# Hybrid decoder step: many small reorderings, transposed sample rows, and cache-tile stores issued from ScalarE's queue

**Profiler page.** The page is one execution under the profiler, slowest core; times in us unless marked ns, Lnnn a source line. Parts: engine busy times, 40 slices in busy tenths (PEclk is TensorE's granted clock), DMA queues, the critical chain, the costliest instruction groups (busy, mean ns, idle before and its releaser), DMA issues.

```text
span 1244.3 us, 24255 instructions; the slowest of 8 cores (1230.7 to 1244.3 us)
## 1 busy us (share of the span) xinstructions
PE 1055.3 (85%) x8646; PEld 691.8 (56%) x8728; DVE 492.6 (40%) x930; ACT 417.5 (34%) x855; POOL 198.5 (16%) x351
## 2 busy tenths in 40 slices
PE   1886977988999789988998899978587998999896
PEld 0665534766577657665676657764354543444342
DVE  2444221543345333623254334433123356565433
ACT  3546222432444234422343244423222311544111
POOL 1004220024001420023002400142010011101000
PEclk9998997998999999988999899989888898999998
DMA  9889998799888987789679896998958575778842
GB/s 238 233 206 248 195 200 213 198 222 226 209 253 223 264 207 218 213 219 228 169 212 239 224 223 194 217 245 214 221 131 207 148 145 114 156 197 205 241 155 72
DMA packets 148521, 253.28 MB, mean 204 GB/s; under 512 B 18066, under 2 KB 117490, under 8 KB 144131
## 3 DMA queue, kind: packets, MB, share of 16 engines
q0 software_dynamic: 32080, 108.07, 41.3%
q1 hardware_dynamic: 102467, 128.56, 36.1%
q10 hardware_dynamic: 13856, 15.09, 3.9%
HBM read 215.74 MB, written 122.07 MB: 271 GB/s over the span
## 4 chain that ended last, share of the span: by engine, by line
PE 61%; DMA 14%; SPq 6%; issue 6%; ACT 6%; DVE 6%; ACTq 0%; DVEq 0%; POOLq 0%; POOL 0%
PE bank L1267 20%; PE bank L1264 18%; PE bank L1460 7%; DMA kvs<-kv 5%; PE bank L1392 5%; SPq L1220 4%; DMA xt<-xo 3%; PE bank L1466 3%; PE bank L1312 2%; DMA lmt<-lm 2%; DMA kvo<-st 2%; DVE ad L1734 1%; ACT st L1495 1%; DMA kv<-ckv 1%; DMA xt<-xc 1%
## 5 line engine op out<-in xcount | busy, mean ns | idle before, releaser
L1267 PE MATMUL bank<-hTo,wbf 128*128 128x512 bf16 (+1 forms) x1685 | 277.9, 314 | 16.6 <-DVE sg L1623 5.6
L1264 PE MATMUL bank<-wbf,hTo 128*128 128x256 bf16 (+1 forms) x1728 | 212.6, 286 | 4.7 <-ACT st L1495 4.6
L1267 PEld LDWEIGHTS bank<-hTo,wbf 128*128 128x128 bf16 x1728 | 128.3, 98 | 144.9 <-issue 27.9
L1264 PEld LDWEIGHTS bank<-wbf,hTo 128*128 128x128 bf16 (+1 forms) x1728 | 174.1, 102 | 37.0 <-issue 6.9
L1875 POOL DMA_DIRECT2D kvs<-ckv x96 | 53.6, 559 | 559.8 <-PE bank L1267 262.2
L1561 ACT ACTIVATE Pt<-bank 128x512 bf16<-128x512 f32 (+2 forms) x132 | 73.6, 559 | 147.4 <-DVE bank L1723 142.9
L1723 DVE SCALAR_TENSOR_TENSOR bank<-bank,Tt 128x512 f32<-128x512 f32 (+2 forms) x132 | 85.0, 650 | 77.6 <-PE bank L1288 42.3
L1264 PE MATMUL bank<-wbf,hTc 128*128 128x256 bf16 x768 | 93.0, 282 | 5.1 <-ACT Vn L1501 5.1
L1267 PE MATMUL bank<-hTc,wbf 128*128 128x512 bf16 x362 | 85.1, 387 | 6.1 <-ACT kT L1553 3.3
L1264 PEld LDWEIGHTS bank<-wbf,hTc 128*128 128x128 bf16 x768 | 76.6, 101 | 17.4 <-issue 6.1
L1734 DVE RECIPROCAL ad<-ad 128x256 f32<-128x256 f32 x48 | 83.7, 1743 | 0.0
(11 more groups left out here) (159 smaller groups left out, 1292.3 us busy)
## 6 DMA issues: line engine op xcount, KB each, us to landing
kvs<-ckv POOLq DMA_DIRECT2D x96, 576.0 KB, 8.4
wbf<-win POOLq DMA_DIRECT2D x60, 512.0 KB, 10.7
kv<-ckv SPq DMA_DIRECT2D x96, 256.0 KB, 5.3
kvs<-kv SPq DMA_DIRECT2D x96, 256.0 KB, 9.1
kv<-ckv SPq DMA_DIRECT2D x144, 128.0 KB, 5.6
kvo<-st ACTq DMA_DIRECT2D x48, 256.0 KB, 7.1
kvs<-kv SPq DMA_DIRECT2D x96, 128.0 KB, 5.0
V<-Vn POOLq DMA_DIRECT2D x168, 64.0 KB, 6.2
```

Source lines behind the costliest of these rows:

```text
L1264: ins = h.matmul(bk(s.b)[0:n, dst:dst + 256], src[:, k, t0:t0 + n], wbf[w.j][:, k, :], start=(k == 0), stop=(k == 15), skip_group_check=many)
L1267: ins = h.matmul(bk(s.b)[:, dst:dst + n], wbf[w.j][:, k, coff:coff + 128], src[:, k, t0:t0 + n], start=(k == 0), stop=(k == 15), skip_grou ...
```

**Old kernel.**

| | before |
| --- | --- |
| time, median of 2 runs | 1247.78 us (1246.82 to 1248.74) |
| the profiled execution's own time | 1245.9 us |
| span of its slowest core | 1244.3 us (cores 1230.7 to 1244.3) |
| TensorE busy | 1055.3 us, 85% |
| VectorE, ScalarE, GpSimd busy | 492.6, 417.5, 198.5 us |
| DMA moved | 253.28 MB, mean 204 GB/s |
| issues of cache-tile stores on SyncE's queue | 288 (96 of 256 KB, 96 of 128 KB, 48 of 64 KB, 48 of 60 KB) |
| issues of cache-tile loads on SyncE's queue | 240 |

**Reference program.**

```python
h = rms_norm(x, norm_pre)                       # D_MODEL 2048
z = einsum('btd,de->bte', h, w_in)              # q | k | v | gate_attn | conv a | conv b | gate_conv
# attention: 12 heads x 128, patterns (window, dilation) (128,1), (512,4), (2048,16),
# relative bias on all logits, the three results merged by their softmax denominators;
# samples attend to cache_kv (2048 rows per stream) and to their new rows
u = c_a * sigmoid(c_b)                          # conv branch, 512 channels, the last 30 u cached
c = depthwise_causal_conv(u_pad, conv_dw_w, conv_dw_b)          # width 31
c = silu(layer_norm(c, conv_ln_g, conv_ln_b))
c = einsum('btc,ce->bte', c, conv_pw_w) + conv_pw_b
mix = concat([att * silu(g_att), c * silu(g_conv)])
y = einsum('bte,ed->btd', mix, w_out)
return x + rms_norm(y, norm_post), new_conv, new_kv   # new_kv of samples: cache shifted by 4 rows
```

**Change tried.** The stores of the cache tiles go out on ScalarE's queue, at the place of the same step in its order, ahead of the casts. The 16 sample rows of the output are computed as columns (the weights stationary, 16 columns moving, 256 matmuls), copied to SBUF and transposed back into rows. The broadcast of the pre-norm row is made on chip from one row by a matmul with ones, in place of a DMA of 1 MB. The conv cache rows have two buffers, and their loads are issued ahead. The weaving counts columns of products in place of steps, and the cache steps of a pair spread over its whole length, those of the last pair partly into the gate products. The copies from DRAM to DRAM go at half the rate in the first stage and faster at the end. The diagonal matrices are built earlier, the pointwise products of the later rows stand later, the first products and the normalisation steps stand in another order, and the first weights wait for other tiles of x.

```diff
+    nprow = tile("nprow", 2048, at=78848)
...
-    ccr = tile("ccr", 512, at=o_hc + 24576).rearrange("p (b c) -> p b c", b=4)
+    ccr = [tile(f"ccr{i}", 512, at=o_hc + 24576 + 4096 * i).rearrange("p (b c) -> p b c", b=4) for i in range(2)]
...
-    Dg = [tile(f"Dg{i}", 31 * 128, BF16, at=a).rearrange("p (k c) -> p k c", k=31) for i, a in enumerate((16640, 34496, 82432, 90368))]
+    Dg = [tile(f"Dg{i}", 31 * 128, BF16, at=a).rearrange("p (k c) -> p k c", k=31) for i, a in enumerate((34496, 82432, 16640, 90368))]
...
+    yT = tile("yT", 256, at=60416)
...
-        for n, f in enumerate(main):
+        total = sum(c for _, c in main)
+        spent = 0
+        for f, c in main:
             f()
-            due = [(n + 1) * len(side) // len(main) for side in sides]
+            spent += c
+            due = []
+            for side, lo, hi in sides:
+                part = (spent / total - lo) / (hi - lo)
+                due.append(len(side) if part > 0.9999 else max(0, int(part * len(side))))
             while any(a < d for a, d in zip(at, due)):
-                for i, side in enumerate(sides):
+                for i, (side, _, _) in enumerate(sides):
                     if at[i] < due[i]:
                         side[at[i]]()
                         at[i] += 1
+        return at
...
+    setup.id, setup.cp, setup.np = d_id.next(), d_cp.next(), d_gbc.next()
+    setup.ones = p_set.next()
     setup.p = p_set.next()
+    setup.gb = [pe_cp.next() for _ in range(4)]
     setup.pe = pe_cp.next()
+    setup.gbc = [(a_hT.next(), v_hT.next()) for _ in range(2)]
...
-            w = add("w", j=j, u=u, need=need, land=((), ((d_xt[0].sem, 16),), ((d_xt[2].sem, 16),))[len(U)] if len(U) < 3 else ())
+            w = add("w", j=j, u=u, need=need, land=(((d_xt[0].sem, 16),), ((d_xt[1].sem, 16),), ((d_xt[3].sem, 16),))[len(U)] if len(U) < 3 else ())
...
-        return [VO(p, 0), VO(p, 1), VO(p, 2), BW(p, 2), VO(p, 3), VC(p, 3), BW(p, 3), VC(p, 2), VC(p, 1), BW(p, 1),
-                VC(p, 0, True), BW(p, 0)]
+        return (long(VO(p, 0), VO(p, 1), VO(p, 2)) + short(BW(p, 2), 0) + long(VO(p, 3), VC(p, 3)) + short(BW(p, 3), 0)
+                + long(VC(p, 2), VC(p, 1)) + short(BW(p, 1), 0) + long(VC(p, 0, True)) + short(BW(p, 0), 0))
...
-    fill = {1: [KO(0, 0)], 2: [VO(0, 0)], 3: [KO(0, 1), Q(0, 0), KT(0, 0)], 4: [VO(0, 1), Q(1, 0)], 5: [KO(0, 2), VO(0, 2)],
+    fill = {0: [KO(0, 0)], 1: [VO(0, 0)], 3: [KO(0, 1), Q(0, 0), KT(0, 0)], 4: [VO(0, 1), Q(1, 0)], 5: [KO(0, 2)], 6: [VO(0, 2)],
             7: [KO(0, 3), VO(0, 3), Q(0, 1), KT(0, 1)], 8: [Q(1, 1), BW(0, 2)], 9: [QS(0), BW(0, 3)], 10: [VC(0, 0)], 11: [KVS(0)],
             12: [VC(0, 1), KC(0, 0)], 13: [KC(1, 0), BW(0, 0)], 14: [VC(0, 2), KS(0)], 16: [KC(0, 1)]}
     for it in range(NT + 3):
         if it == 8:
-            copy_rate(7000)
+            copy_rate(14000)
+        if 0 <= it - 2 < NT:
+            x3(it - 2)
         if it < NT:
             x1(it)
         if 0 <= it - 1 < NT:
             x2(it - 1)
-        if 0 <= it - 2 < NT:
-            x3(it - 2)
...
+        last = None
         for b in range(4):
             for u in range(2):
-                def first(b=b, u=u):
+                def first(b=b, u=u, last=last):
                     stores(b, u)()
+                    if last:
+                        last()
                     casts(b, u)()
-                out += [first, trans(b, u), score(b, u), value(b, u)]
-        return out
+                out += [first, trans(b, u), score(b, u)]
+                last = value(b, u)
+        return out + [last]
...
+        def ccr_load(cc):
+            def f():
+                s = CR[cc] = add("ccrload", cc=cc, i=cc % 2, after=ccr_free[cc % 2] + hTc_free)
+                s.load = d_ccr[cc % 2].next()
+            return f
+
+        CR = {}
+
         def cache_rows(cc):
             def f():
-                nonlocal ccr_free
                 b, _ = pj.next()
-                s = add("ccr", cc=cc, b=b, after=ccr_free + C_free)
-                s.load = d_ccr.next()
+                s = add("ccr", cc=cc, b=b, i=cc % 2, load=CR[cc].load)
                 s.pe = pe_ccr.next()
                 s.out = v_up.next()
                 s.need = bank(b, s.out)
-                ccr_free = (s.pe,)
+                ccr_free[cc % 2] = (s.pe,)
                 up_done[cc].append(s.out)
+                if cc < 2:
+                    ccr_load(cc + 2)()
...
-            cut_at = len(DD) * 2 // 3
-            late = [lambda: None] * 4 if p == 0 else []
-            weave(F, A, late + DD[:cut_at])
-            weave(V_steps(n), after_A, DD[cut_at:])
+            F += long(Q(2 * n, 0), Q(2 * n, 1), KC(2 * n, 0), KC(2 * n, 1), KO(n, 0), KO(n, 1), KVS(n), Q(2 * n + 1, 0)) + short(KT(n, 0), 1024)
+            F += long(Q(2 * n + 1, 1)) + short(QS(n)) + long(KO(n, 2), KO(n, 3)) + short(KS(n), 64)
+            F += long(KC(2 * n + 1, 0)) + short(KT(n, 1), 1024) + long(KC(2 * n + 1, 1, True))
+            V = V_steps(n)
+            cut = sum(c for _, c in F) / sum(c for _, c in F + V)
+            weave(F + V, (A, 0, cut), (after_A, cut, 1), (DD, 0.08 if p == 0 else 0, 1))
...
-            weave(F, A, DD)
+            cut = sum(c for _, c in F)
+            cut = cut / (cut + 4 * 8192)
+            rest = DD[weave(F, (A, 0, 1), (DD, 0, 1 / cut))[1]:]
...
-    copy_rate(15000)
+    copy_rate(11800)
     cv = add("convout", ut=a_ut.now())
     cv.done = [d_convl.next(), [d_convs.next() for _ in range(4)][-1]]
-    wo_tail = (*cv.done, *(sum((slot_free2[i] for i in range(7, 11)), ())), pe_ccr.now())
-    F = [CG(oc, c) for oc in range(4) for c in range(3)]
-    F[3:3] = [wo_quarter(0, 2, wo_tail)]
-    F[8:8] = [wo_quarter(0, 3, wo_tail)]
-    weave(F, later)
+    F = [x for oc in range(4) for x in long(CG(oc, 0), CG(oc, 1)) + short(CG(oc, 2), 256)]
+
+    def diag_steps(cc, after):
+        def f():
+            for h in range(2):
+                Dg_ready[cc] = v_D.next()
+                add("diag", cc=cc, h=h, after=after, out=Dg_ready[cc])
+        return f
+
+    Dg_ready = {}
+    F[1:1] = short(diag_steps(0, att_end + C_free + (v_u.now(), v_uf.now())), 0)
+    F[4:4] = short(wo_quarter(0, 3, (*cv.done, pe_ccr.now())), 0)
+    weave(F, (rest, 0, 0.5), (later, 0, 1))
+    cache_end = (v_k16.now(), a_v16.now(), pe_dt.now(), pe_ds.now(), pe_dv.now(), v_acc.now(), v_sps.now(), a_kts.now(), a_pts.now(), v_fin.now(), *(g.now() for g in d_ks))
     mix_end = (v_mix.now(), v_an.now(), a_ad.now(), v_rec.now())
+    wo_quarter(0, 2, cache_end)()
...
+    def sample_columns():
+        b, _ = pr.next()
+        s = add("yT", b=b, mixr=(v_mix.now(), v_fin.now(), cm_done[2]), wo=tuple(wo_done), free=(v_ca.now(),))
+        s.pe = pe_yT.next()
+        s.out = a_yT.next()
+        s.need = bank(b, s.out)
+        YT.append(s)
...
+    def sample_rows(n4):
+        def f():
+            if n4 == 0:
+                o = O[8] = Step("otile", tt=8, b={})
+                o.i, o.need = yo_ring.next()
+                o.s4, o.yo = [], []
+            O[8].b[n4] = bankq.pop(0)
+            out_bank(8, n4)()
+        return f
+
...
-            s.mixr = (v_cmix.now(),)
+            if tt == 8:
+                s.need = bank(b)
+            s.mixr = (cm_done[0 if tt < 4 else 1 if tt < 8 else 2],)
             s.wo = tuple(wo_done)
             s.pe = pe_y.next()
-            after_product(8192, s.pe)
+            after_product(8192 if tt < 8 else 512, s.pe)
...
-    M += [diag[0], diag[1], taps[0](0), diag[2], diag[3], wo_quarter(1, 0, cg_end), taps[1](0), taps[2](0), taps[3](0), wo_quarter(1, 1, cg_end)]
+    M += [diag_steps(1, mix_end + cache_end), diag_steps(2, cg_end), taps[0](0), diag_steps(3, cache_end), wo_quarter(1, 0, cg_end), taps[1](0), taps[2](0), taps[3](0), wo_quarter(1, 1, cg_end)]
...
-    M += [both(tt, n4) for tt in range(2, 4) for n4 in range(4)]
+    M += [both(tt, n4) for tt in range(2, 3) for n4 in range(4)]
     M += [pwise(oc, 1) for oc in range(4)]
-    M += [both(4, n4) for n4 in range(4)]
+    M += [both(tt, n4) for tt in range(3, 4) for n4 in range(4)]
+    M += [both(tt, n4) for tt in range(4, 7) for n4 in range(4)]
     M += [pwise(oc, 2) for oc in range(4)]
-    M += [both(tt, n4) for tt in range(5, 9) for n4 in range(4)]
+    M += [both(7, 0), both(7, 1), sample_columns, both(7, 2), both(7, 3)]
+    M += [sample_rows(n4) for n4 in range(4)]
...
-            elif s.kind == "dstore":
-                t = s.t
-                e.wait_ge(t.load)
-                if t.ct > 2:
-                    r0 = 1536 + 128 * (t.ct - 3) - 4
-                    dst = kvs_d[t.b, r0:r0 + 128, :].rearrange("t (x c) -> t x c", x=2)[:, :, 256 * t.p:256 * t.p + 256]
-                    h.dma_start(out=dst, in_=kv32[t.i]).then_inc(t.kept[0], 16)
-                else:
-                    for x in range(2):
-                        for g0, g1 in (((0, 32),) if t.ct else ((1, 17), (17, 32))):
```

(131 more changed lines are left out.)

**After the run.** Change in run time: +4.3%.

The changed kernel takes 1303.81 us (median of 11 runs); the kernel before took 1248.82 us beside it. The ratio is 1.043, with a 95% interval of 1.040 to 1.046: slower by 4.3%. In some executions of any of these kernels all the cores of a die are disturbed at once and take longer, so ratios leave such executions out, and waits are read on a core of an undisturbed die only.

The account below looks back on a forecast made before the run. With TensorE busy 85% of the span, its idle time, about 190 us, was taken as what matters. From 1248 us, 51 us of gains off and 21 us of loss added gave 1218 us, range 1190 to 1250.

Parts of the forecast that it names:

- its loss: Stores on ScalarE's queue: 288 issues of about 0.6 us, ahead of casts, evictions and exponentials, were to cost some 21 us.
- its gains: Everything but the stores' move: 12 + 20 + 6 + 5 + 5 + 3 = 51 us, the last for later pointwise products.
- The wait for hb: Normalisation stage: norm row broadcast on chip and cache copies at half rate were to take 12 us off 39.6 us.
- the one for the conv cache rows: Conv cache rows: loading ahead into two buffers was to remove nearly all of 21.5 us, counted as 20 us.
- the one for the first diagonals: First diagonals: building them during the gate products was to save 5 us of a 5.9 us wait.
- the one for k: Waits for k: cache steps spread into the gate products were to save some 6 us of 22.3 us.
- The 256 narrow matmuls of the sample rows: Sample rows: 6.4 us at 25 ns each, in place of 14 us; 5 us gain taken with the transposes.
- 24 long bursts at 0.9 us: Bursts of eight stores on ScalarE, 4.8 us each, show behind TensorE's steps: 24 at 0.9 us, some 21 us.
- short ones for nothing: Bursts of four stores on ScalarE, 2.4 us each, were given no cost in the sum.
- steps of 3.5 us of TensorE: TensorE's steps between two evictions were taken as about 3.5 us, so only the long store bursts show.
- late stores: Stores start later than on SyncE, so cache slots come free later; no price in the 1218 us sum.
- The strongest way to the other side: 48 bursts stalling TensorE 1.5 us each (72 us), late slots 10 us in the last two pairs: 1279 us; slower had 0.12.

**Why the prediction was wrong.**

The prediction was 1218 us (range 1190 to 1250), the time is 1304 us. The kernel is slower because ScalarE is held while it issues the 288 cache-tile stores, ahead of the evictions and exponentials that TensorE waits for. With the stores alone put back on SyncE's queue the kernel is 103 us faster than the change. The forecast failed in its loss, the price of this move; its gains came right in sum, but not term by term.

- **The gains held in sum.** The prediction added up 51 us for all that is not the stores' move. With the stores left on SyncE's queue and the rest of the change kept, the kernel ran at 0.961 of the kernel before: 49 us gained.
- **The gains, one by one: in part luck.** All waits of TensorE on core 0 fell from 175.1 us before to 122.4 us with the stores on SyncE. The wait for hb, the normalised rows that TensorE transposes, fell from 39.6 to 14.0 us (12 us were taken), the one for the conv cache rows from 21.5 us to nothing (20 us taken), the one for the first diagonals from 5.9 to 2.5 us (5 us taken), and the one for k, VectorE's casts of cache keys, from 22.3 to 3.7 us (6 us taken). The waits for pts, the exponentials of the sample scores, fell from 26.8 to 2.5 us, and the prediction had no term for them. New waits took much of it back: 14.1 us for sg, where VectorE gates the attention results, 9.3 us for weights and 9.2 us for a quarter of w_out. So gains that were too small or left out met waits that were left out too, and that they nearly cancelled wasn't foreseen. Which of the many moves gave which of these was not separated. The 256 narrow matmuls of the sample rows took 6.54 us, where 6.4 us was forecast. But the work behind the last matmul of the output grew: before, the kernel ended 9.7 us after it (1234.6 to 1244.3 us), after the change 14.3 us after the last product ahead of the transposes back into rows (1283.4 to 1297.7 us), as all four banks of the sample rows are finished behind it. So of the 7 us saved in matmuls (14 us, an estimate from 216 ns a matmul, to 6.54 us) about 3 us are left, and 5 us had been taken.
- **The step that failed is the price of the stores on ScalarE.** The prediction gave them 21 us: 24 long bursts at 0.9 us, short ones for nothing. Measured, the move costs 103 us, the difference between the change (1.043 of the time before) and the same kernel with the stores put back on SyncE (0.961). This is the cause of the slower kernel. The same move alone, made in the kernel before, cost 137 us (1386 against 1248.8 us). The 0.9 us had no working: by the prediction's own figures a burst of 4.8 us behind a step of 3.5 us leaves 1.3 us, and even that would have made 31 us.
- **It was wrong about the short bursts.** The bursts of four issues were taken to hide behind steps of 3.5 us of TensorE. With only the 96 whole-tile stores (24 bursts of four) on ScalarE's queue the kernel lost 28 us, though such a burst holds ScalarE for 2.9 us only. There is little slack: even with the stores on SyncE TensorE waited up to 0.8 us at a time for the evictions of st and Vn, results that ScalarE copies out of a bank as soon as the product is done. What still runs ahead of such an eviction when the product ends delays TensorE at once.
- **It was wrong about the long bursts.** With only the 192 strided stores (24 bursts of eight) there the kernel lost 81 us, 3.4 us for each burst. A burst was priced at 8 x 0.6 = 4.8 us; it held ScalarE for 6.0 us on average, and one at 400 us in the changed kernel for 6.93 us; some of the strided issues took up to 1.9 us, and the casts stand behind it, about 1 us more, ahead of the exponential that TensorE needs.
- **It left out what a stall does to the clock.** In the stretch at 400 us, behind 2.82 us of idle time, the granted clock was 0.71 for 3 us and 0.83 for the next 5 us, where it had been 1.00. From the kernel with the stores on SyncE to the change, the mean clock of core 0 fell from 0.952 to 0.924, and TensorE's busy time for the same products rose by 33 us (1051.3 to 1083.9 us), beside 72 us more of waits for ScalarE. The other kernels point the same way: over all cores the mean clock was 0.930 in the change and 0.932 where small copies held ScalarE, but 0.950 with late stores on SyncE and 0.954 with early ones. The Trainium skill, TensorE: Matmul & The Clock Gate, What's actually happening, says that the two levels are 1.2 and 2.4 GHz and that the clock rises with activity and falls when the engine idles; the fall to 0.71 behind the idle time agrees.
- **Held engine or late stores.** The prediction named late stores and gave them no price in its sum. Both are real, unequal in size: 288 small copies of 8 KB that hold ScalarE in the same places, with every tile stored early from SyncE, cost 84 us; stores sent from SyncE but only as late as ScalarE would have sent them cost 21 us. Each figure is good to about 10 us. The late stores also delayed the loads that SyncE issues behind them, and what the copies themselves cost the DMA was not separated, so the shares are estimates.
- **DMA traffic was not the limit.** The bytes moved stayed nearly the same (253.28 and 252.25 MB), and the busy share of the DMA engines between 400 and 600 us fell from 0.88 to 0.79 with the change. The Trainium skill, DMA: Bandwidth & Descriptors, Issuing engines are not separate DMA queues, says that transfers started by any engine run on the same 16 DMA engines, and that several issuers only save the time to initiate, "which is usually small relative to the DMA itself". On the first, the trace shows that the packets only changed queue (102467 and 13856 before, 55093 and 61088 after); which engines carried them is not read here. On the second it agrees, and shows where it bites: an issue of 0.6 us (median) is small beside 5.9 us to landing, but it is ScalarE's time.

The strongest way to the other side in the prediction, 48 bursts at 1.5 us and 10 us for late slots, had the mechanism and gave 82 us, still 21 us short of the 103 us measured.

**What to carry to other kernels.**

The issue of a DMA isn't in an engine's busy time, so "ScalarE is 34% busy" says nothing of the room for 288 issues on its queue. What counts is how long the burst is and what stands behind it in that engine's order: if TensorE's banks are emptied there, a burst of even 2.9 us is felt (1.2 us of the kernel's time each). Of the two queues tried here, such work belongs on that of the engine that evicts nothing (SyncE, though it waits much); GpSimd's was not tried. The price of such a stall is the idle time and the slower clock behind it: 72 and 33 us on core 0 here.

**What the hardware showed that was not expected.**

- Issues of one and the same kind of store vary: on ScalarE's queue, in the changed kernel, the 192 strided ones took 561 to 1892 ns (median 639), the 96 whole ones 562 to 1883 ns (median 595).
- Moving the stores alone cost the old order 137 us and the new order 103 us: the price of the same 288 issues depends on the order of the work around them. What in that order makes the difference stays open.
- A matmul of 16 columns followed the next after 25.5 ns (256 in 6.54 us), though each loads its own 128 x 128 weights, whose load takes 96 ns from start to end. The Trainium skill, TensorE: Matmul & The Clock Gate, Wait — 56ns, not 53.3ns?, says that start-to-start never drops below about 25 ns however few the columns are; the trace agrees.
